# Half-width units, full transposes by twos and a later gather in the experts' loop of a diffusion block kernel

## The chip, the cores and the metric

The kernel runs on one core of a Trainium2 chip. The metric is the device time of one execution in microseconds. Of the kernel before, three runs took 2203.31, 2203.99 and 2204.79 us; their median, 2203.99 us, is the number that a prediction has to be held against. All data are 32-bit floats, in memory and in the matmuls.

## The reference, cut to what matters

Two layers of a hybrid backbone, each with mixers (gated linear attention, delta net, softmax attention) and then a feed-forward part. The feed-forward part of the second layer is a mixture of experts over 256 latent tokens of width 1024, with eight experts of inner width 2816, two of which are chosen for each token. The change touches only this part.

```
def swiglu(h, w_gu, w_down):
    g, u = jnp.split(h @ w_gu, 2, axis=-1)
    return (jax.nn.silu(g) * u) @ w_down

def moe_swiglu(h, w_router, b_router, w_gu, w_down):
    logits = h.astype(F32) @ w_router.astype(F32) + b_router.astype(F32)
    top_v, top_i = lax.top_k(logits, TOP_K)
    top_w = jax.nn.softmax(top_v, axis=-1)
    combine = jnp.sum(jax.nn.one_hot(top_i, N_EXPERTS, dtype=F32) * top_w[..., None], axis=-2)
    y = jnp.zeros(h.shape, F32)
    for e in range(N_EXPERTS):
        y = y + combine[..., e:e + 1] * swiglu(h, w_gu[e], w_down[e]).astype(F32)
    return y.astype(h.dtype)
```

## The kernel before, in words

Every engine has a program of its own, written out by hand in the order in which it runs, and semaphores tie them together; no scheduler moves anything. Weights stream from memory through a ring of 11 blocks of 512 KB each. SyncE issues a load for a block as soon as TensorE has released the block eleven places earlier (the semaphore `ring_free`), and TensorE waits for `ring_full` of a block before it uses it (`block_in`).

An expert takes up to 96 tokens (`SLOTS`), as three groups (`g`) of 32. For each expert TensorE does the following, in this order.

- Gather: 64 matmuls with a one-hot table bring the expert's tokens into `xe`, columns first. They fill PSUM bank 5 (four of the eight column blocks k) and bank 4 (the other four), each of which ScalarE copies out (`gathered`).
- Gate and up products, `gate_up(sb)` for six "supers" sb. Supers 0 to 4 hold 512 inner columns each, as 12 units: a unit is 128 inner columns f for one token group g, gate and up side by side, so 256 moving columns. The array is used in four column strips of 32, and four units run in it at once: that is a round. A wide super has three rounds for each of the eight k and takes eight blocks of the ring. The last super has only 256 inner columns, six units. They are padded with two repeated ones to eight, so two rounds for each k (`moe_rounds`), and four blocks.
- ScalarE takes the silu of the gate half (line 1627), VectorE multiplies it with the up half (line 2187), and the product lies token-major in `mact`. TensorE then turns it (`transposed(sb)`, line 1209): for each round four matmuls against the identity, one for each strip of 32. There are 12 of them for a wide super and 8 for the last one. They fill bank 4 for even supers and bank 5 for odd ones, and ScalarE copies the result to `mactT` (`copy_T`, line 1613).
- Down products: for each of 22 blocks f, 12 matmuls of 256 columns (line 1238). The first of every four f waits until the turned super that it reads has been copied.
- Scatter (line 1152): 24 matmuls in another division of the array (four row strips of 32), issued for the expert before between the steps of super 0; VectorE adds the result to the stream.

A super is turned one super later, behind the products of the next one. Super 4 is turned behind those of super 5, the gather for the next expert follows it directly, then come the down products, and super 5 is turned ahead of down block 10. The trace counts every 32-bit matmul as two instructions with a weight load each, and every `transpose` as one.

## Time and profile before

| | |
|---|---|
| three runs, median | 2203.99 us (2203.31 to 2204.79) |
| the profiled execution: its own time | 2215.16 us |
| the profiled execution: span of the trace | 2213.4 us |
| TensorE busy | 2087.2 us (94%), 26602 matmul instructions |
| VectorE, ScalarE, GpSimd busy | 453.1, 400.9, 159.4 us |
| loaded and stored | 402.98 MB |
| gate and up products, busy time of lines 1181 and 1187 in the experts' part | 448.2 and 47.4 us |
| down products, line 1238 | 232.8 us |

The profiled execution is 11 us longer than the median of the runs that were not profiled. Busy time of an engine is the union of its instructions, so four matmuls that run beside each other in the strips count once. The experts' part takes up the stretch from about 1406 us to 2202 us of the span. "issue" as a releaser means that the engine waited for nothing that the profile shows.

### The profile page before, as it was taken

The page shows a single profiled execution, that of the slowest core. Times are in us where ns is not written, and L with a number is a line of the kernel's source. Part 1 is how long each engine was busy: PE and PEld are TensorE (multiplying, and loading weights), DVE is VectorE, ACT ScalarE, POOL GpSimd, SP SyncE. Part 2 cuts the span into 40 slices and gives each one's busy share as a digit, 9 for nine tenths or more (in the row PEclk, how much of TensorE's full clock was granted, in tenths as well). Part 3 has the DMA queues.
Part 4 walks back from the last instruction along what each step waited for, and adds up shares of the span by engine and source line. Part 5 has one row for each costly group of instructions (what it writes and reads, how often), then busy time and mean ns, then how long its engine had stood idle before and what let it go on. Part 6 is the DMA issues. An engine that isn't in the chain of part 4 may idle for free.

```text
span 2213.4 us, 57553 instructions
## 1 busy us (share of the span) xinstructions
PE 2087.2 (94%) x26602; PEld 1446.8 (65%) x26602; DVE 453.1 (20%) x1051; ACT 400.9 (18%) x912; POOL 159.4 (7%) x234
## 2 busy tenths in 40 slices
PE   6999789899999999999988898999999999999997
PEld 2575458744444444445655587899688898988785
DVE  1056435611000000011554254200000000000000
ACT  3013543312000000001144232450000001000000
POOL 0002036210000000000010450000000000000000
PEclk8999889989999999999998899999999999999998
DMA  9222440062222222222333602499999999999995
GB/s 346 56 69 74 154 153 4 4 178 70 77 78 79 80 77 69 77 73 58 86 91 129 154 4 60 167 351 368 352 359 354 364 335 348 368 348 364 340 362 206
DMA packets 216213, 402.98 MB, mean 182 GB/s; under 512 B 12192, under 2 KB 82848, under 8 KB 215840
## 3 DMA queue, kind: packets, MB, share of 16 engines
q1 hardware_dynamic: 215968, 399.23, 52.8%
q8 instruction: 213, 3.49, 0.6%
q14 instruction: 32, 0.26, 0.0%
HBM read 398.13 MB, written 1.05 MB: 180 GB/s over the span
## 4 chain that ended last, share of the span: by engine, by line
PE 90%; DMA 3%; ACT 3%; DVE 2%; issue 2%; SPq 0%; DVEq 0%; ACTq 0%
PE ps L1181 19%; PE ps L1043 14%; PE ps L1238 10%; PE ps L623 7%; PE ps L1062 7%; PE ps L619 4%; PE ps L1002 4%; DMA ring<-in_w_mod 2%; PE ps L558 2%; PE ps L816 2%; PE ps L1187 2%; PE ps L834 2%; PE ps L827 1%; PE ps L1209 1%; PE ps L574 1%
## 5 line engine op out<-in xcount | busy, mean ns | idle before, releaser
L1181 PE MATMUL ps<-ring,arena 128*32 128x256 f32 x7936 | 448.2, 379 | 1.9 <-issue 1.8
L1181 PEld LDWEIGHTS ps<-ring,arena 128*32 128x32 f32 x7936 | 362.3, 110 | 67.0 <-issue 6.9
L1043 PE MATMUL ps<-aT,ring 128*128 128x512 f32 x704 | 302.7, 593 | 3.4 <-ACT aT L1349 3.4
L1043 PEld LDWEIGHTS ps<-aT,ring 128*128 128x128 f32 x704 | 133.4, 190 | 172.6 <-issue 170.6
L1238 PE MATMUL ps<-ring,arena 128*32 128x256 f32 x4224 | 232.8, 379 | 0.0
L1238 PEld LDWEIGHTS ps<-ring,arena 128*32 128x32 f32 x4224 | 192.8, 110 | 33.7
L623 PE MATMUL ps<-aT,ring 128*128 128x512 f32 (+1 forms) x448 | 171.5, 541 | 6.0 <-ACT aT L1349 5.9
L1062 PE MATMUL ps<-arena,ring 128*128 128x512 f32 x352 | 151.3, 592 | 1.6 <-DVE arena L2079 1.6
L2060 DVE SCALAR_TENSOR_TENSOR hT<-ps,mcol,hT 128x256 f32<-128x256 f32 x104 | 43.6, 478 | 517.4 <-PE ps L1152 316.7
L623 PEld LDWEIGHTS ps<-aT,ring 128*128 128x128 f32 x448 | 85.5, 193 | 89.3 <-issue 81.3
L1062 PEld LDWEIGHTS ps<-arena,ring 128*128 128x128 f32 x352 | 66.8, 190 | 86.1 <-issue 83.7
L2187 DVE TENSOR_TENSOR arena<-arena,ps 128x384 f32<-128x384 f32 (+1 forms) x48 | 25.6, 532 | 421.6 <-ACT arena L1627 421.6
L558 PE MATMUL ps<-ring,par 128*32 128x512 f32 x384 | 70.4, 839 | 31.3 <-DMA ring<-in_w_mod 31.2
L1627 ACT ACTIVATE arena<-ps 128x384 f32<-128x384 f32 (+1 forms) x48 | 22.7, 473 | 425.9 <-PE ps L1181 352.2
L619 PE MATMUL ps<-ring,aT 128*128 128x256 f32 x448 | 98.1, 380 | 0.0
L619 PEld LDWEIGHTS ps<-ring,aT 128*128 128x128 f32 x448 | 84.8, 190 | 15.4 <-issue 4.2
L1002 PE MATMUL ps<-aT,ring 128*128 128x512 f32 (+1 forms) x256 | 86.9, 501 | 0.0
L1002 PEld LDWEIGHTS ps<-aT,ring 128*128 128x128 f32 x256 | 50.1, 197 | 35.4 <-issue 31.8
L2079 DVE TENSOR_TENSOR arena<-arena,ps 128x512 f32<-128x512 f32 x22 | 14.1, 684 | 287.0 <-PE ps L1043 287.0
L1570 ACT ACTIVATE arena<-ps 128x512 f32<-128x512 f32 x22 | 11.9, 594 | 277.0 <-PE ps L1043 277.0
L834 PE MATMUL ps<-arena 64*64 64x64 f32 x1280 | 56.0, 221 | 2.1 <-issue 2.1
L2320 POOL TENSOR_TENSOR arena<-arena,par 128x256 f32<-128x256 f32 x80 | 56.1, 732 | 0.0
(245 smaller groups left out, 2020.9 us busy)
## 6 DMA issues: line engine op xcount, KB each, us to landing
ring<-in_moe_gu SPq DMA_DIRECT2D x352, 512.0 KB, 6.6
ring<-in_moe_down SPq DMA_DIRECT2D x176, 512.0 KB, 6.2
ring<-in_w_mod SPq DMA_DIRECT2D x96, 512.0 KB, 7.0
ring<-in_w_in SPq DMA_DIRECT2D x44, 512.0 KB, 3.8
ring<-in_ffn_gu SPq DMA_DIRECT2D x44, 512.0 KB, 3.5
ring<-in_ffn_down SPq DMA_DIRECT2D x22, 512.0 KB, 3.6
ring<-in_w_out SPq DMA_DIRECT2D x8, 512.0 KB, 12.0
ring<-in_w_out SPq DMA_DIRECT2D x16, 256.0 KB, 11.6
```

Of the source, the lines that this page charges most:

```text
L558: mm = pe.matmul(out[32 * j:32 * j + 32, :], cond[:, 2 * j + kk, :], ring[:, s[j], 512 * kk:512 * kk + 512], start=(kk == 0), stop=(kk == 1))
L619: mm = pe.matmul(ps[bank][:, 256 * t:256 * t + 256], aT[:, k, P * tile:P * tile + P], w[k // 4][:, k % 4, :], start=(k == 0), stop=(k == K ...
L623: mm = pe.matmul(ps[bank][:, t0:TOK], w[k // 4][:, k % 4, P * half:P * half + P], aT[:, k, t0:TOK], start=(k == 0), stop=(k == KD - 1))
L816: mm = pe.matmul(ps[one_][r, HD * h:HD * h + HD], AL[d][k - 2][r, h, :], T[d][r, h, :], start=True, stop=True)
L834: mm = pe.matmul(ps[two][r, HD * h:HD * h + HD], Y[d][r, h, :], U[r, h, :], start=True, stop=True)
L1002: mm = pe.matmul(ps[bank][:, 0:t1 - t0], w[k // 4][:, k % 4, P * half:P * half + P], aT[:, k, t0:t1], start=(k == (4 if i < 2 else 0)), st ...
L1043: mm = pe.matmul(ps[banks[2 * u + x]][:, :], w[:, k4, P * x:P * x + P], aT[:, k, :], start=(k == 0), stop=(k == KD - 1))
L1062: mm = pe.matmul(ps[m][:, :], ring[:, s, P * m:P * m + P], act[:, f, :], start=(f == 0), stop=(f == FC - 1))
L1181: mm = pe.matmul(out, x, ring[:, s[0]:s[0] + 2, c0:c0 + P], start=first, stop=(k == KD - 1), skip_group_check=True)
L1187: mm = pe.matmul(ps[banks[r // 2]][32 * j:32 * j + 32, o + P * u:o + P * u + P], x, ring[:, s[u], c0:c0 + P], start=(first and u == 0), st ...
L1238: mm = pe.matmul(ps[6 + g // 2][32 * j:32 * j + 32, 256 * (g % 2):256 * (g % 2) + 256], mactT[:, SLOTS * f + 32 * g:SLOTS * f + 32 * g + 3 ...
L2320: tt(AL[d][k - 2], AT[d], rep(level_mask(1 - d, k), 1, 4), ALU.mult).then_inc(S["masked"], G.up("masked"))
```

## The change

Four edits, all in the experts' part.

1. The six units of the last super are no longer padded to eight. The first four are a full round; the last two, (f 21, g 1) and (f 21, g 2), are cut into two half units of 64 inner columns each, which makes one round of 128 moving columns (`moe_width`). ScalarE and VectorE handle this half round by an instruction of its own.
2. `transposed` uses one full 128x128 transpose for each full round in place of four strip matmuls. The half round keeps four strip matmuls, now of 64 columns.
3. The supers are turned by twos: 0 and 1 behind super 2, 2 and 3 behind super 4, 4 and 5 ahead of down block 4. ScalarE's copies move with them.
4. The gather for the next expert no longer stands ahead of the down products. Its eight column blocks k are issued one at a time ahead of down blocks 8 to 15, and ScalarE copies them out after the turned supers 4 and 5.

TensorE's program from the last wide super of an expert to the end of its down products, before. L1181 are the gate and up products, L1209 the turns, L1133 the gather, L1238 the down products.

```order
L1181 MATMUL ps<-ring,arena 32x256 x96
L1209 MATMUL ps<-par,arena 32x128 x12
L1181 MATMUL ps<-ring,arena 32x256 x64
L1209 MATMUL ps<-par,arena 32x128 x12
L1133 MATMUL ps<-arena 32x96 x64
L1238 MATMUL ps<-ring,arena 32x256 x120
L1209 MATMUL ps<-par,arena 32x128 x8
L1238 MATMUL ps<-ring,arena 32x256 x144
```

The same place now. L1188 are the gate and up products, L1215 the full transposes, L1221 the half round's, L1138 the gather, L1251 the down products.

```order
L1188 MATMUL ps<-ring,arena 32x256 x96
L1215 MATMUL ps<-par,arena 128x128 x6
L1188 MATMUL ps<-ring,arena 32x256 x4
L1188 MATMUL ps<-ring,arena 32x128 x4
...
L1251 MATMUL ps<-ring,arena 32x256 x48
L1215 MATMUL ps<-par,arena 128x128 x4
L1221 MATMUL ps<-par,arena 32x64 x4
L1251 MATMUL ps<-ring,arena 32x256 x48
L1138 MATMUL ps<-arena 32x96 x8
L1251 MATMUL ps<-ring,arena 32x256 x12
L1138 MATMUL ps<-arena 32x96 x8
```

The pair of L1188 rows with x4 stands eight times, and the pair of L1138 and L1251 goes on until the eighth gather piece. The turn of super 4 and the gather have left the place ahead of the down products.

On ScalarE, at the end of one expert, before: L1627 is the silu, L1613 the copy of a turned super, L1604 the copy of a gathered bank, L1637 the copy of the down products.

```order
L1627 ACTIVATE arena<-ps 128x256
L1613 COPY arena<-ps 128x384
L1604 COPY arena<-ps 128x384 x2
L1613 COPY arena<-ps 128x256
L1637 COPY arena<-ps 128x768
```

Now (L1641 and L1642 the silu, L1626 the copy of a turned super):

```order
L1641 ACTIVATE arena<-ps 128x64
L1642 ACTIVATE arena<-ps 128x128
L1626 COPY arena<-ps 128x384
L1626 COPY arena<-ps 128x192
```

The gathered banks are copied after these two, by L1617. The diff, cut to its core:

```diff
 def moe_rounds(sb):
-    units = [(4 * sb + u // SG, u % SG) for u in range(12 if sb < SUPERS - 1 else 6)]
-    while len(units) % 4:
-        units.append(units[len(units) - 6])
-    return [units[i:i + 4] for i in range(0, len(units), 4)]
+    units = [(4 * sb + u // SG, u % SG, 0) for u in range(12 if sb < SUPERS - 1 else 4)]
+    rounds = [units[i:i + 4] for i in range(0, len(units), 4)]
+    if sb == SUPERS - 1:
+        rounds.append([(FC - 1, g, part) for g in (1, 2) for part in range(2)])
+    return rounds
+
+def moe_width(sb, r):
+    return P // 2 if sb == SUPERS - 1 and r == 1 else P
...
-            def gather(places):
-                for hf in range(2):
-                    bank = 5 - hf
-                    pe.wait_ge(*G.emptied(bank))
-                    for q in range(4):
-                        k = 4 * hf + q
...
+            def gather(places, first=0, last=KD):
+                for k in range(first, last):
+                    bank, q = 5 - k // 4, k % 4
+                    if q == 0:
+                        pe.wait_ge(*G.emptied(bank))
...
                                 if s[1] == s[0] + 1:
-                                    mm = pe.matmul(out, x, ring[:, s[0]:s[0] + 2, c0:c0 + P], start=first,
+                                    mm = pe.matmul(out, x, ring[:, s[0]:s[0] + 2, c0:c0 + w], start=first,
                                                    stop=(k == KD - 1), skip_group_check=True)
...
-                for r in range(len(rounds)):
+                for r in range(len(moe_rounds(sb))):
+                    if moe_width(sb, r) == P:
+                        mm = pe.transpose(ps[bank][:, P * r:P * r + P], mact[:, 3 * sb + r, :], ident)
+                        if r == 0:
+                            pay_all(mm)
+                        continue
                     for j in range(4):
-                        mm = pe.matmul(ps[bank][32 * j:32 * j + 32, P * r:P * r + P],
-                                       mact[:, 3 * sb + r, 32 * j:32 * j + 32], ident, start=True, stop=True)
-                        if r == 0 and j == 0:
-                            pay_all(mm)
+                        part = ident.rearrange("p (g h c) -> p g h c", g=2, h=2)[:, :, j // 2, :]
+                        mm = pe.matmul(ps[bank][32 * j:32 * j + 32, P * r:P * r + 64],
+                                       mact[:, 3 * sb + r, 32 * (j % 2):32 * (j % 2) + 32], part, start=True, stop=True)
...
-                    if sb >= 1:
+                    if sb in (2, 4):
+                        transposed(sb - 2)
                         transposed(sb - 1)
+                for bank in (6, 7):
+                    pe.wait_ge(*G.emptied(bank))
                 if after is not None:
                     pe.wait_ge(S["gm"], G.now("gm"))
-                    gather(after)
-                for bank in (6, 7):
-                    pe.wait_ge(*G.emptied(bank))
                 for f in range(FC):
                     s = block_in()
-                    if f == 10:
+                    if after is not None and 8 <= f < 8 + KD:
+                        gather(after, f - 8, f - 7)
+                    if f == 4:
+                        transposed(SUPERS - 2)
                         transposed(SUPERS - 1)
...
+                copy_T(SUPERS - 2)
+                copy_T(SUPERS - 1)
                 if gathers:
                     gathered()
-                copy_T(SUPERS - 1)
```

## Rows read from the trace of the kernel before

**Rows 1.** The page: busy time by engine (share of the span), instructions.

```profile
PE 2087.2 (94%) x26602; PEld 1446.8 (65%) x26602; DVE 453.1 (20%) x1051; ACT 400.9 (18%) x912; POOL 159.4 (7%) x234
```

**Rows 2.** Waits of TensorE's matmuls, 1425 to 2200 us: total, times, longest.

```profile
PE ps L1133 <- issue: 7.7, 7, 1.7
PE ps L1181 <- issue: 1.8, 4, 0.6
```

**Rows 3.** Waits of the DMA queue, 1320 to 2213 us.

```profile
SPq L437 <- PE ps L1181: 255.2, 127, 6.4
SPq L437 <- PE ps L1238: 179.7, 158, 5.7
```

**Rows 4.** Windows: length, busy PE, PEld, DVE, ACT, POOL, clock, DMA share, GB/s.

```profile
10.00:40.00 30.00, 24.23 (x112) 10.24 (x112) 4.91 (x8) 7.87 (x14) 0.00 (x0) 0.86 1.07 390
1623.00:1721.30 98.30, 97.36 (x2031) 88.11 (x2026) 6.42 (x14) 7.36 (x15) 0.00 (x0) 1.00 0.98 351
2116.70:2160.00 43.30, 42.68 (x883) 37.43 (x877) 2.04 (x4) 3.71 (x8) 0.00 (x0) 1.00 1.04 372
2170.00:2185.00 15.00, 15.00 (x295) 10.38 (x287) 0.00 (x0) 0.37 (x1) 0.00 (x0) 1.00 1.01 389
```

**Rows 5.** Chain of waits, 1605 to 1710 us: start, length, what, instructions.

```profile
1606.94 5.18 PE ps L1181 x96
1612.12 2.80 PE ps L1152 x48
...
1622.93 7.77 PE ps L1181 x144
1630.70 0.66 PE ps L1209 x24
1631.35 10.36 PE ps L1181 x192
...
1650.14 2.62 PE ps L1187 x96
```

**Rows 6.** One line's instructions: the transposes of line 737 (ns, min/median/max).

```profile
L737 PE MATMUL ps<-par,arena x160: 272/273/332, 259.9 to 1210.5; 128*128 128x128 f32 x160
```

**Rows 7.** Timeline of TensorE between 257 and 1190 us: start, length, instructions.

```profile
267.56 0.66 PE L737 MATMUL ps<-par,arena 128*128 128x128 f32 x4
268.14 0.66 PE L749 MATMUL ps<-arena 128*64 128x128 f32 x8
...
1189.27 0.98 PE L737 MATMUL ps<-par,arena 128*128 128x128 f32 x7
```

**Rows 8.** Timeline of TensorE, turn of super 5, 1590.5 to 1591.4 us.

```profile
1590.78 0.62 PE L1209 MATMUL ps<-par,arena 128*32 128x128 f32 x16
1591.21 0.40 PE L1238 MATMUL ps<-ring,arena 128*32 128x256 f32 x4
```

**Rows 9.** Groups by line, 1320 to 2213 us: busy, mean ns, idle before.

```profile
L1181 PEld LDWEIGHTS ps<-ring,arena 128*32 128x32 f32 x7936 | 362.3, 110 | 67.0 <-issue 6.9
L1133 PE MATMUL ps<-arena 128*32 128x96 f32 x1024 | 27.8, 257 | 8.9 <-issue 8.9
```

**Rows 10.** Timeline of all engines, 1572.5 to 1582 us: one gather.

```profile
1574.12 2.08 PE L1133 MATMUL ps<-arena 128*32 128x96 f32 x82
1574.27 0.42 DVE L2187 TENSOR_TENSOR arena<-arena,ps 128x256 f32<-128x256 f32 x1 [6.90 <-ACT arena L1627]
1574.43 0.48 ACT L1613 COPY arena<-ps 128x384 f32<-128x384 f32 x1 [0.27 <-PE ps L1209]
...
1576.98 1.03 PE L1133 MATMUL ps<-arena 128*32 128x96 f32 x40 [0.77 <-issue]
```

**Rows 11.** Timeline of TensorE, 1770 to 1775.5 us: the longest such stop.

```profile
1770.38 2.06 PE L1133 MATMUL ps<-arena 128*32 128x96 f32 x87
1774.17 0.94 PE L1133 MATMUL ps<-arena 128*32 128x96 f32 x35 [1.73 <-issue]
```

**Rows 12.** DMA queues, 1622.93 to 1721.26 us: packets, MB, share.

```profile
q1 hardware_dynamic: 15990, 34.28, 97.3%
q8 instruction: 16, 0.26, 1.1%
```

**Rows 13.** The ring's loads: from issue to landing.

```profile
DMA to landing us min/median/max: 3.4/6.3/15.2
```

More of the change, by code:

```diff
@@ L1121, in scatter_tables @@
                     G.filled(bank, "tables")
-            def gather(places):
-                for hf in range(2):
-                    bank = 5 - hf
-                    pe.wait_ge(*G.emptied(bank))
-                    for q in range(4):
-                        k = 4 * hf + q
-                        for tile in range(2):
-                            for j in range(4):
-                                o = P * k + 32 * j
-                                mm = pe.matmul(ps[bank][32 * j:32 * j + 32, SLOTS * q:SLOTS * q + SLOTS],
-                                               btok[:, tile, o:o + 32], places[:, tile, :],
-                                               start=(tile == 0), stop=(tile == 1), skip_group_check=True)
-                                if q == 0 and tile == 0 and j == 0:
-                                    pay_all(mm)
-                    mm.then_inc(S["xe_psum"], 1)
-                    G.filled(bank, "xe")
+            def gather(places, first=0, last=KD):
[3 more added lines that the diff above has]
+                        pe.wait_ge(*G.emptied(bank))
+                    for tile in range(2):
+                        for j in range(4):
+                            o = P * k + 32 * j
+                            mm = pe.matmul(ps[bank][32 * j:32 * j + 32, SLOTS * q:SLOTS * q + SLOTS],
+                                           btok[:, tile, o:o + 32], places[:, tile, :],
+                                           start=(tile == 0), stop=(tile == 1), skip_group_check=True)
+                            if q == 0 and tile == 0 and j == 0:
+                                pay_all(mm)
+                    if q == 3:
+                        mm.then_inc(S["xe_psum"], 1)
+                        G.filled(bank, "xe")
             def scatter(places, e=None):
@@ L1174, in gate_up @@
                             o = 256 * (r % 2)
-                            for j, (f, g) in enumerate(units):
-                                out = ps[banks[r // 2]][32 * j:32 * j + 32, o:o + 256]
+                            w = moe_width(sb, r)
+                            for j, (f, g, part) in enumerate(units):
+                                out = ps[banks[r // 2]][32 * j:32 * j + 32, o:o + 2 * w]
                                 x = xe[:, k, 32 * g:32 * g + 32]
-                                c0 = (WIDE if not last else 256) * kk + P * (f - 4 * sb)
+                                c0 = (WIDE if not last else 256) * kk + P * (f - 4 * sb) + w * part
                                 first = k == 0 and r % 2 == 0
                                 if s[1] == s[0] + 1:
-                                    mm = pe.matmul(out, x, ring[:, s[0]:s[0] + 2, c0:c0 + P], start=first,
+                                    mm = pe.matmul(out, x, ring[:, s[0]:s[0] + 2, c0:c0 + w], start=first,
                                                    stop=(k == KD - 1), skip_group_check=True)
@@ L1186, in gate_up @@
                                     for u in range(2):
-                                        mm = pe.matmul(ps[banks[r // 2]][32 * j:32 * j + 32, o + P * u:o + P * u + P],
-                                                       x, ring[:, s[u], c0:c0 + P], start=(first and u == 0),
+                                        mm = pe.matmul(ps[banks[r // 2]][32 * j:32 * j + 32, o + w * u:o + w * u + w],
+                                                       x, ring[:, s[u], c0:c0 + w], start=(first and u == 0),
                                                        stop=(k == KD - 1), skip_group_check=True)
@@ L1201, in transposed @@
             def transposed(sb):
-                rounds = moe_rounds(sb)
                 pe.wait_ge(S["mgu_act"], G.at("mgu_act", acts[sb]))
@@ L1610, in copy_T @@
                 def copy_T(sb):
-                    n = len(moe_rounds(sb))
+                    n = sum(moe_width(sb, r) for r in range(len(moe_rounds(sb))))
                     sc.wait_ge(S["aT_psum"], G.next("aT_psum"))
-                    sc.copy(mactT[:, 384 * sb:384 * sb + P * n], ps[4 + sb % 2][:, 0:P * n]).then_inc(
+                    sc.copy(mactT[:, 384 * sb:384 * sb + n], ps[4 + sb % 2][:, 0:n]).then_inc(
                         S["aT_sb"], G.up("aT_sb"))
@@ L1619, in expert @@
                 for sb in range(SUPERS):
-                    n = len(moe_rounds(sb))
+                    n = SG if sb < SUPERS - 1 else 1
                     c0 = 512 * moe_banks(sb)[0]
@@ L1626, in expert @@
                     G.n["mgu_act"] = G.seen("mgu_act") + 1
+                    if sb == SUPERS - 1:
+                        act_(me[:, sb % 2, 1, 0:64], psum[:, c0 + 256:c0 + 320], ACT.Silu)
                     act_(me[:, sb % 2, 0:n, :], gate, ACT.Silu).then_inc(S["mgu_silu"], G.up("mgu_silu"))
-                    if sb >= 1:
+                    if sb in (2, 4):
+                        copy_T(sb - 2)
                         copy_T(sb - 1)
@@ L2186, in expert @@
                     b = me[:, sb % 2, 0:n, :]
+                    if sb == SUPERS - 1:
+                        tt(mact[:, 3 * sb + 1, 0:64], me[:, sb % 2, 1, 0:64], psum[:, c0 + 320:c0 + 384], ALU.mult)
                     tt(mact[:, 3 * sb:3 * sb + n, :], b, gu[:, :, 1, :], ALU.mult).then_inc(
```

4 lines of the change are left out of this document (2 added, 2 removed).

## The prediction, as it was made before the changed kernel ran

> **What bounds the kernel now.** I read the busy times first: TensorE is busy 94% of the span, no other engine above 20% [rows 1]. The change touches only the experts' part, about 1406 to 2202 us, so the next view is a window of one expert's period: 98.30 us, TensorE busy for 97.36 of them at clock 1.00 (the level of 2.4 GHz), the DMA engines at share 0.98 with 351 GB/s [rows 4]. Both look full, and the waits decide between them. In 775 us TensorE's matmuls wait for no load at all; what they wait for is "issue", 7.7 us in the gather and 1.8 us in the gate and up products [rows 2]. The DMA queue does wait for TensorE, 255.2 and 179.7 us at the two main lines [rows 3]. So TensorE's own length sets the period and the loads follow it. The chain of waits gives that length in pieces that can be priced [rows 5]: 144 instructions of 256 columns in 7.77 us, which is 0.432 us for a round of 8 (four strips, two instructions each).
>
> The margin behind it is smaller than that sounds. An expert loads 66 blocks of 524,288 bytes, 34.6 MB. At the 351 GB/s of the window that is 98.6 us, at the 372 GB/s of another stretch [rows 4] 93.0 us, at the 389 to 390 GB/s of the best ones [rows 4] 88.8 us. Any cut below about 93 us an expert could meet the loads.
>
> **Edit 1, half units.** For each of 8 k the last super goes from two rounds of 256 columns to one of 256 and one of 128. The row for 8 instructions of 128 columns in the same strips is the split round: 96 in 2.62 us, 0.218 us for 8 [rows 5]; the turns give the same, 24 in 0.66 us. So 0.432 - 0.218 = 0.214 us is saved 64 times (8 experts by 8 k): 13.7 us. The one thing that could spoil it is the weight loads, since their number stays: they keep their path busy 362.3 us for 7936, 45.7 ns each [rows 9], and 8 at that pace would be 0.365 us, leaving (0.432 - 0.365) x 64 = 4.3 us. I take 13.7, because the split round and the gather (96 columns, still shorter) both run faster than that pace with as many loads. The extra instruction on ScalarE and on VectorE costs nothing: the product of super 5 is wanted at down block 4, after four blocks of 12 matmuls, 3 rounds each, 4 x 1.30 = 5.2 us; silu, multiplication and the two small ones together take well under 2 us by the 0.42 us of one such step [rows 10].
>
> **Edits 2 and 3, transposes.** Before, an expert's turns cost five times 0.655 us (24 instructions) and once 0.43 us (1590.78 to 1591.21) [rows 5, 8], all at full rate: 3.71 us. Now they are three visits. The nearest rows are the transposes of line 737, the same operation between other divisions of the array: four of them, from their start to that of the next form, take 268.14 - 267.56 = 0.58 us, and seven start over 0.98 - 0.27 = 0.71 us, 0.118 us apart [rows 6, 7]. Six would be 0.58 + 2 x 0.118 = 0.82 us. On top comes entering the full array from the strips, which run out of step with each other. For that the scatter is a guide, as it too changes the division: 48 instructions (6 times 0.432 = 2.59 us) take 2.80, 0.21 us more [rows 5]. The 0.58 holds the way out already, so I add 0.15 for the way in: 0.97 us for a pair of supers, against 1.31 before. Third visit: four transposes 0.58, way in 0.15, the half round of 64 columns between its stream (0.11) and a full one (0.218), say 0.16: 0.89 us against 0.655 + 0.43 = 1.09. Saved per expert 0.34 + 0.34 + 0.20 = 0.88 us, in all 7.0 us. The bounds: with no price for entering it is 7.0 + 8 x 0.45 = 10.6 us; if each of the 24 visits costs 0.6 us instead of 0.15, it is 7.0 - 10.8 = -3.8 us, a loss.
>
> The Trainium skill ("TensorEngine Tiling (Array Packing)", section "Key Properties") says that changing the tiling mode drains the array, which speaks against this edit; the 0.21 us of the scatter agrees with a price of that kind, and the transposes must be full ones, as the same page's restrictions exclude 32-bit transpose mode under column tiling.
>
> What is queued behind the later turns is safe: down block 0 needs super 0, turned behind super 2, some 30 us earlier; block 4 needs super 1; super 5's product was priced above; the turned supers 4 and 5 are copied at 0.48 us each [rows 10] and wanted at blocks 16 and 20. The banks 4 and 5 are free when each pair comes. Blocks of the ring are released by the first matmul after a super as before.
>
> **Edit 4, the gather among the down products.** Its 64 matmuls remain and cost the same. What can go is the stop in the middle of it. Of the seven gathers inside the loop each stops once: in one, 82 records run until about 1575.95 and the next starts at 1576.98; in the longest, the pause lasts until 1774.17 [rows 10, 11]. The waits show 7.7 us for seven [rows 2]; since a matmul is drawn 0.25 us long while the next normally starts 0.03 us after it, each hides 0.22 more: 9.2 us. Is it the wait for bank 4, which super 4's turn still held? ScalarE's copy ends at 1574.43 + 0.48 = 1574.91 [rows 10], 2 us ahead of the restart, and the pause varies from 0.9 to 2.0 us though the copy does not. The better reading is the supply of instructions. The instruction queue brought 16 packets in one expert's period [rows 12], which had 2031 + 2026 matmuls and weight loads of TensorE [rows 4]: 254 for each packet. A gather alone is 256 of them and is issued within 2.7 us, where the average packet lasts 98.3 / 16 = 6.1 us. Spread over eight down blocks, a block with its gather piece is 24 + 16 matmuls and as many loads, 80 instructions in 1.30 + 0.33 = 1.63 us, 49 a microsecond against 95 in the gather now. By either reading the stop goes, since bank and instructions are both there in time. I take all 9.2 us; the bounds are 0 (it moves along) and 10 (the 1.8 us at line 1181 partly go too).
>
> The Trainium skill ("Runtime: NRT & Kernel Launch", section "Instruction fetch mechanics") has blocks of 256 instructions fetched ahead and calls their cost mostly hidden; the block size agrees with the 254 above, while the pauses in rows 10 and 11 show, if my reading holds, that it isn't hidden where small matmuls follow each other.
>
> **The loads under a shorter period.** TensorE's period falls by 1.71 + 0.88 + 9.2 / 7 = 3.9 us to 94.4 us. The loads need 93.0 at 372 GB/s. A block lands 6.3 us after its issue (median) [rows 13] and is issued when the one eleven earlier is released, about 10 x 1.30 = 13 us before its use, so some 6 us are in reserve now, and they shrink. I set 2 us in all for times when a late block does stop TensorE.
>
> **The sum.** 13.7 + 7.0 + 9.2 - 2 = 27.9 us. The profiled execution would go from 2215.2 to 2187.3 us. It stands 11 us above the median of the runs, and most of that may lie outside the experts' part; I carry the same difference over: 2203.99 - 27.9 = 2176 us. Its own range: both bounds of edits 1 to 3 are unlikely together, so about 2171 to 2184.
>
> **The rivals.**
>
> The loads become the bound. For it: share 0.98 throughout. Against it: TensorE never waited for them, and three stretches show 372 to 390 GB/s. If the sustained pace is 93 us and its variation costs another 2, the period is 95 to 96.5 us: 1.8 to 3.3 us saved by each of 8 experts, 14 to 26 us, so 2178 to 2190; I call it this case from 2184 up, typically 2187. The Trainium skill ("DMA: Bandwidth & Descriptors", section "Where 436 GB/s comes from") puts memory to SBUF at about 358 GB/s for a core; by that an expert would need 96.6 us and only (98.3 - 96.6) x 8 = 14 us could be saved, 2190 us. The 372 to 390 GB/s of rows 4 are above it.
>
> The stop moves with the gather, or comes back elsewhere (at the split rounds, which issue as densely as the turns). For it: the few waits at line 1181. Against it: the rate of 49 a microsecond. Then 27.9 - 9.2 = 18.7 us are saved: 2185 us.
>
> Nothing changes: the period of 98.3 us was the loads' after all, with the queue's waits for TensorE a mere shift in the ring: 2204 us. Against it stands that TensorE waits for no load.
>
> Slower: the clock. Transposes and shorter rounds leave the array less work, and the granted clock could fall to the lower level of 1.2 GHz within an expert. In the window it is 1.00 although TensorE pauses for up to 2 us in the gather [rows 4, 11]; in the window from 10 to 40 us, with gaps, it is 0.86. At half clock a stretch costs as much again as it holds of work, so the 28 us are used up when more than 28 / 8 = 3.5 us of each expert's work runs at the lower level. With 5 us an expert it is 40 - 28 = 12 us slower, 2216 us.
>
> **How the numbers follow.** As forecast 0.70, the loads 0.14, the stop stays 0.09, nothing 0.03, slower 0.04. The range that leaves out no more than two in ten goes from 2170 (no price for entering the full array) to 2189 (most of the loads' case and the stop's). Within 0.2%, 4.4 us, counts as no change for what a measurement of this kernel can tell. Faster by more than that 0.93, within it 0.03, slower 0.04.
>
> **What would show it.** Right: the last super with 0.65 us for each k in place of 0.864; transposes 0.11 to 0.12 us apart, with a visit of six near 1.0 us; no idle time at the gather's line; an expert's period of 94.4 us; GB/s up to about 366; clock 1.00. Wrong: TensorE waiting for ring loads in each expert (the loads), pauses of 1 to 2 us ending in "issue" at other lines (instructions), a granted clock under 1.00 in the windows (the clock), a half round of 0.3 us or more (weight loads), or a visit of 1.5 us (draining).

## The result, and the profile after

The changed kernel took 2175.69 us (median of four runs, 2173.3 to 2176.23) against 2204.39 us before; the ratio is 0.9867, with a 95% interval of 0.985 to 0.9884. It is 28.7 us faster. A later comparison on one chip, runs of both side by side, gave 2176.65 and 2206.07 us, ratio 0.9869 (0.9847 to 0.9891).

Its profiled execution took 2176.23 us, with a span of 2174.4 us. The page's first line answers to [rows 1]:

```profile
PE 2063.3 (95%) x25706; PEld 1355.7 (62%) x25706; DVE 453.7 (21%) x1059; ACT 398.2 (18%) x920; POOL 159.4 (7%) x234
```

TensorE has 896 matmul instructions fewer than before and as many weight loads fewer: 8 x 112, since an expert's turns went from 136 to 24. The half units left the count as it was and made 512 of them shorter.

The two spans differ by 39.0 us, ten more than the medians. To see where, I measure the experts' part of a trace from the start of the first gather matmul to the start of the last scatter matmul. It went from 793.4 to 761.0 us, so 32.4 us less. The remaining 6.5 us lie in the shared part, which is the same code in both: the first gather begins at 1406.2 us in the one and at 1399.7 in the other. That part varies from one execution to the next; the kernel before, profiled a second time, had its first gather at 1391.8 us and an experts' part of 790.1 us.

Windows of two experts' periods after the change (length, busy PE, PEld, DVE, ACT, POOL, clock, DMA share, GB/s), which answer to [rows 4]:

```profile
1607.77:1701.88 94.11, 94.11 (x1920) 70.51 (x1916) 6.42 (x15) 7.00 (x16) 0.00 (x0) 1.00 1.01 370
1701.88:1796.50 94.62, 94.37 (x1920) 73.97 (x1916) 6.42 (x15) 7.00 (x16) 0.00 (x0) 1.00 1.01 369
```

The period fell from 98.30 us to 94.11 and 94.62, TensorE is busy for all or nearly all of it, the loads come faster (370 GB/s against 351), and the clock is 1.00. The chain of waits over the first of these periods (start, length, what, instructions), to be read beside [rows 5, 8]:

```profile
1625.40 0.81 PE ps L1215 x6
1626.20 7.91 PE ps L1188 x144
1634.11 2.69 PE ps L1194 x96
1636.80 10.36 PE ps L1188 x192
1647.16 0.80 PE ps L1215 x6
1647.96 5.34 PE ps L1188 x128
1653.30 5.23 PE ps L1251 x96
1658.53 0.59 PE ps L1215 x4
1659.12 0.25 PE ps L1221 x8
1659.37 5.18 PE ps L1251 x96
1664.55 0.33 PE ps L1138 x16
1664.88 1.29 PE ps L1251 x24
```

A visit of six transposes lasts 0.80 us to the first matmul behind it, and the way in makes it 0.92 (the last matmul of 256 columns starts 0.310 us before the first transpose, where it starts 0.196 us before its successor of the same form). The last super takes 5.34 us in this chain, 5.22 from its first start to that of the down products, 0.653 us for each k against 0.864. A gather piece costs 0.33 us between two down blocks. There is no piece with "issue" in this period.

The waits of TensorE's matmuls from 1415 to 2170 us (total, times, longest), against [rows 2]:

```profile
PE ps L1138 <- issue: 1.1, 3, 0.6
PE ps L1158 <- issue: 1.0, 1, 1.0
PE ps L1251 <- issue: 0.7, 1, 0.7
```

The gather's 7.7 us are down to 1.1, the 1.8 at the gate and up products are gone, and no matmul of this stretch waits for a load. The one at L1158 is the last scatter, which the kernel before has too. Loads still land in time, at the median 0.3 us later after their issue than before [rows 13]:

```profile
DMA to landing us min/median/max: 3.3/6.6/15.0
```

### The profile page after: what moved, and what is told of

It is laid out like the page before. It is cut to its first block, busy times and chain, and to the rows that moved or that the text cites. A ratio compares the mean times of both kernels' runs of the same rounds, so it can differ in the third digit from the quotient of the medians.

```text
span 2174.4 us, 55769 instructions
## 1 busy us (share of the span) xinstructions
PE 2063.3 (95%) x25706; PEld 1355.7 (62%) x25706; DVE 453.7 (21%) x1059; ACT 398.2 (18%) x920; POOL 159.4 (7%) x234
## 4 chain that ended last, share of the span: by engine, by line
PE 90%; DMA 3%; ACT 3%; DVE 2%; issue 1%; POOL 0%; SPq 0%; DVEq 0%; POOLq 0%; ACTq 0%
PE ps L1188 19%; PE ps L1049 14%; PE ps L1251 11%; PE ps L629 7%; PE ps L1068 7%; PE ps L625 4%; PE ps L1008 4%; PE ps L564 2%; DMA ring<-in_w_mod 2%; PE ps L822 2%; PE ps L1194 2%; PE ps L840 2%; PE ps L833 1%; PE ps L602 1%; PE ps L580 1%
## 5 line engine op out<-in xcount | busy, mean ns | idle before, releaser
L1188 PE MATMUL ps<-ring,arena 128*32 128x256 f32 (+1 forms) x7936 | 427.2, 372 | 0.0
L1188 PEld LDWEIGHTS ps<-ring,arena 128*32 128x32 f32 x7936 | 332.5, 110 | 81.8 <-issue 5.7
L1251 PE MATMUL ps<-ring,arena 128*32 128x256 f32 x4224 | 244.6, 379 | 0.7 <-issue 0.7
L1251 PEld LDWEIGHTS ps<-ring,arena 128*32 128x32 f32 x4224 | 145.3, 110 | 70.8 <-issue 2.1
L1642 ACT ACTIVATE arena<-ps 128x384 f32<-128x384 f32 (+1 forms) x48 | 21.8, 454 | 376.8 <-PE ps L1188 303.0
L1583 ACT ACTIVATE arena<-ps 128x512 f32<-128x512 f32 x22 | 11.9, 594 | 277.0 <-PE ps L1049 277.0
## 6 DMA issues: line engine op xcount, KB each, us to landing
ring<-in_w_out SPq DMA_DIRECT2D x16, 256.0 KB, 10.5
```

The source lines that it names most:

```text
L1188: mm = pe.matmul(out, x, ring[:, s[0]:s[0] + 2, c0:c0 + w], start=first, stop=(k == KD - 1), skip_group_check=True)
L1251: mm = pe.matmul(ps[6 + g // 2][32 * j:32 * j + 32, 256 * (g % 2):256 * (g % 2) + 256], mactT[:, SLOTS * f + 32 * g:SLOTS * f + 32 * g + 3 ...
```

## The experiments

What was left to settle: which edit brought what, whether the stops were a shortage of instructions (theory A) or the wait for bank 4 (theory B), and how far the loads were from being the bound. To compare traces I split each experts' part into its stops and the rest. A stop is where two successive matmuls start over 0.45 us apart (0.05 us is normal and taken off; the last scatter, 1.3 us in all kernels, is left out). The rest is TensorE's own work, with any shorter pauses in it.

| kernel | experts' part, us | stops, us (number) | rest, us | timed ratio (95%) |
|---|---|---|---|---|
| before, first trace | 793.4 | 12.8 (12) | 780.5 | 1 |
| before, second trace | 790.1 | 9.0 (9) | 781.1 | 1 |
| edit 1 alone | 785.5 | 17.7 (12) | 767.8 | 0.9999 (0.9978 to 1.0021) |
| edit 2 alone | 781.3 | 2.4 (3) | 778.9 | 0.9979 (0.996 to 0.9999) |
| edit 3 alone | 793.2 | 11.9 (13) | 781.3 | 1.0024 (1.0004 to 1.0044) |
| edits 2 and 3 | 775.6 | 3.0 (4) | 772.6 | 0.9945 (0.9921 to 0.9969) |
| edit 4 alone | 784.0 | 1.9 (3) | 782.1 | 0.998 (0.9959 to 1.0001) |
| edits 1, 2 and 3 | 777.7 | 17.1 (12) | 760.6 | 0.9951 (0.9935 to 0.9967) |
| all four, gather in one bunch | 775.2 | 11.6 (9) | 763.6 | 0.9912 (0.988 to 0.9944) |
| all four, first trace | 761.0 | 2.7 (4) | 758.3 | 0.9867 (0.985 to 0.9884) |
| all four, second trace | 760.0 | 2.1 (3) | 758.0 | 0.9869 (0.9847 to 0.9891) |

The split is of one execution each; the ratios are of several, in which the shared part varies too, so the two columns agree only roughly. The two traces of before differ by 3.8 us in their stops, so a difference of that size between two single traces says little. A ratio is estimated from all runs of both kernels and is not the quotient of the two medians.

**Before, once more.** No edit.

> The kernel before once more, for a second trace of it: how much of the stops is the same from one execution to the next. Theory A (instruction supply, a delivery that shares the DMA engines with the ring's loads): the stops stand at the same places, in the middle of the seven gathers, and their lengths differ from the first trace by up to a microsecond each; the experts' part (first gather to last scatter) within some 5 us of 793.4 us. Theory B (a wait for bank 4): the lengths repeat, as ScalarE's copy does.

Measured: 2197.39 us in one run, 2203.27 the median of before beside it. The gather stopped seven times again, 6.2 us by its waits against the 7.7 of [rows 2], and single stops differ from the first trace by up to 0.9 us:

```profile
PE ps L1133 <- issue: 6.2, 7, 1.5
```

That is more than ScalarE's copy varies (0.48 us each time), as theory A has it.

**Edit 1 alone.** The last super in rounds of 256 and 128 columns; turns, supers and gather as in the kernel before.

```diff
-    units = [... for u in range(12 if sb < SUPERS - 1 else 6)]   # padded to 8
+    units = [... for u in range(12 if sb < SUPERS - 1 else 4)]   # and a round of 4 half units
```

> Edit 1 alone: the kernel before with the last super's last two units cut into half units, everything else as before. By my sum the last super goes from 0.864 to 0.650 us for each k, 64 times, so 13.5 to 13.7 us less than before, ratio about 0.9938. The gathers still stand ahead of the down products and still stop seven times for 1 to 2 us. Rival, weight loads set the pace of the half round: only 4 us. Rival, the loads of the ring are the bound: little or nothing, with waits of TensorE on the ring.

Measured: 2202.75 us against 2200.89, ratio 0.9999. The rest fell by 12.7 to 13.3 us, as forecast, but the stops grew to 17.7 us. Waits of its matmuls (L1139 is the gather, L1189 the gate and up products):

```profile
PE ps L1139 <- issue: 11.9, 7, 2.6
PE ps L1189 <- issue: 2.4, 4, 1.0
PE ps L1139 <- ACT arena L1626: 0.6, 1, 0.6
```

Seven stops in the gather as before, with 11.9 us in place of the 7.7 of [rows 2]: TensorE came to the gather sooner and stood there longer. In this one trace 5 to 9 us of the 13 came back as stops; by the timed runs nothing of the forecast 13.5 us is left, the interval reaching from 5 us faster to 5 us slower. Only the third line, 0.6 us once, is a wait for ScalarE's copy of super 4.

**Edits 2 and 3 alone.**

```diff
+                    if sb in (2, 4):
+                        transposed(sb - 2)
+                        transposed(sb - 1)
...
+                        mm = pe.transpose(ps[bank][:, P * r:P * r + P], mact[:, 3 * sb + r, :], ident)
```

> Edits 2 and 3 alone: full transposes, supers turned by twos, the gather still ahead of the down products, padded units as before. By the pieces seen in the changed kernel's trace (0.92, 0.92 and about 0.85 us for the three visits against 3.71 us in all before) it is 8 us faster than before. In this kernel bank 4 is free when the gather comes, since super 4 is turned later. Theory A (the gather runs out of instructions): the stop in the middle of the gathers stays, maybe a little shorter with 48 instructions fewer ahead of it, so 8 to 11 us faster. Theory B (the gather waited for bank 4): the stop goes, and 8 + 9 = 17 us are gained.

Measured: 2190.62 us, ratio 0.9945. The experts' part is 14.5 to 17.8 us shorter and no gather stops; TensorE's waits between 1425 and 2165 us, all there are (L1249 are the down products):

```profile
PE ps L1249 <- issue: 1.6, 3, 1.0
```

Taken alone, this is the outcome that I had given to theory B. But the edits took away two things together: the hold on bank 4, and 119 of the 136 matmul instructions of an expert's turns with as many weight loads. The next pair takes them apart.

**Edit 2 alone, edit 3 alone.** The first keeps super 4's turn directly ahead of the gather and its hold on bank 4, with 3 transposes for 24 matmul instructions. The second frees the bank and keeps the strip matmuls.

```diff
 edit 2 alone
+                    if sb >= 1:
+                        transposed(sb - 1)      # each by pe.transpose
 edit 3 alone
+                    if sb in (2, 4):
+                        transposed(sb - 2)
+                        transposed(sb - 1)      # each by four strip matmuls a round
```

> Edit 2 alone: full transposes, but every super turned behind the next one as before, the gather ahead of the down products directly behind the turn of super 4, padded units. Bank 4 is held by the turn of super 4 exactly as in the kernel before, while 24 matmul instructions and as many weight loads ahead of the gather become 3 and 3. Theory B (bank 4): the seven stops stay, 1 to 2 us each. Theory A (instruction supply): they shrink or go. The visits themselves: 0.165 + 0.109 + 0.203 us and 0.114 for the way in, 0.59 us for a visit of three transposes against 0.655, and 0.48 against 0.43 for super 5: 0.3 us an expert, 2 us in all. So 2 us faster by B, 8 to 11 by A.

> Edit 3 alone: supers turned by twos (4 and 5 ahead of down block 4) with strip matmuls as before, the gather ahead of the down products, padded units. The turns cost TensorE the same as before. Both theories let the stops shrink: the 96 instructions of super 4's turn are no longer directly ahead of the gather (A), and bank 4 is free (B). The kernel with edits 2 and 3 had an experts' part of 775.6 us; this one lacks the 8 us of the transposes and should have 783 to 785 us. If the full transposes give nothing by themselves, it has 776.

Measured: edit 2 alone 2199.27 us against 2203.27, ratio 0.9979; edit 3 alone 2207.38 us, ratio 1.0024. Waits of TensorE with edit 2 alone, all there are (L1248 are the down products):

```profile
PE ps L1248 <- issue: 1.4, 3, 1.0
```

and with edit 3 alone (L1137 the gather, L1193 and L1215 split rounds and turns):

```profile
PE ps L1137 <- issue: 6.6, 6, 1.7
PE ps L1193 <- issue: 1.5, 5, 0.5
PE ps L1215 <- issue: 0.7, 1, 0.7
```

With the bank held the gather's stops are gone; with the bank free they are there. Theory B fell. The timeline of one gather with edit 3 alone shows that even the place differs: it stops after 113 matmuls, well inside its second half, for which the bank had been free all along.

```profile
1566.26 2.67 PE L1137 MATMUL ps<-arena 128*32 128x96 f32 x113
...
1570.64 0.52 PE L1137 MATMUL ps<-arena 128*32 128x96 f32 x13 [1.70 <-issue]
```

My expectation for edit 3 was wrong by both theories: the stops did not shrink (11.9 us, between the two traces of before), and the experts' part took 793.2 us in place of 783 to 785. The timed ratio of 1.0024 lies just clear of 1 (1.0004 to 1.0044), so alone this edit gains nothing and may cost a little. Edit 2 alone kept to its price for the visits, the rest fell by 1.6 to 2.2 us of the forecast 2, and its experts' part is 8.8 to 12.1 us shorter, but the timed runs show about 4 us (interval 0.2 to 9 us), less than the 8 to 11 that I had given to theory A.

What all the stops have in common stands in the record of the DMA engines. The instruction queue's packet that began last before TensorE went on began this long before it (from the packets' and the matmuls' start times, minimum, median and maximum over the stops of a trace):

```
before, first trace     2.29  2.40  2.69 us   (12 stops)
before, second trace    2.17  2.36  2.69 us   (9)
edit 3 alone            2.19  2.53  2.67 us   (13)
edit 2 alone            2.23  2.26  2.35 us   (3)
edits 1, 2 and 3        2.34  2.51  2.60 us   (12)
all four                2.48  2.57  2.59 us   (4)
```

So TensorE goes on when a packet of instructions has come, 2.2 to 2.7 us after it began, wherever the stop lies. The Trainium skill ("Runtime: NRT & Kernel Launch", section "Instruction fetch mechanics") calls the cost of going from one block of instructions to the next mostly hidden; of these traces, before, edit 3 alone and edits 1, 2 and 3 show 9 to 17.1 us of it in the open, edit 2 alone and the changed kernel 2.4 and 2.7 us.

The traces show the place of the stops too. Count TensorE's matmuls, weight loads and semaphore waits from the start of the first gather on. Every stop of the traces in this list ends at an instruction whose number leaves 191 when divided by 256, whatever line it belongs to. Over all kernels of the table it is 83 of 84 stops; the one besides is in edit 1 alone and is the wait for ScalarE's copy. Call these places marks. The instruction queue brings one packet for each stretch between two marks (128 in the experts' part of before, 121 in the changed kernel). Taken in order, in the listed traces, a packet begins at most 0.8 us ahead of the moment at which TensorE passes the mark before, at most 4.4 us after it, 2.0 to 2.4 us after it at the median, and TensorE never passes the next mark less than 2.17 us after the packet began. An estimate from these figures: at the median delay 256 instructions can't be passed in less than 2.0 + 2.2 = 4.2 to 2.4 + 2.7 = 5.1 us, and a gather alone issues as many in 2.7 us. This is what the shortage consists of.

It also limits what the pair of edits 2 and 3 shows, since taking instructions out moves all that follows against the marks. In before, 173 to 191 of the 256 matmuls and weight loads of a gather lie between two marks, with the dense turn directly ahead of them; with edit 3 alone it is 222 to 246. With edit 2 alone the first gather of the loop is cut into 127 and 129, and the larger part grows to 219 by the last. The bank is ruled out by the pair. How much of the missing stops is due to fewer instructions, and how much to where the marks fall, was not separated.

**Edit 4 alone, and its bunch.** The gather in eight pieces in the kernel before; and the changed kernel with its gather in one bunch ahead of down block 8.

```diff
 bunch
-                    if after is not None and 8 <= f < 8 + KD:
-                        gather(after, f - 8, f - 7)
+                    if after is not None and f == 8:
+                        gather(after)
```

> Edit 4 alone: the gather in eight pieces ahead of down blocks 8 to 15, strip matmuls for the turns one super at a time as before (super 5 is turned ahead of block 4), padded units as before. Both theories A and B: the seven stops of 1 to 2 us go, 9 us faster than before (ratio 0.996). If the stops merely moved: no gain, with pauses ending in issue at the down products.

> The changed kernel with its gather in one bunch of 64 matmuls ahead of down block 8 in place of eight pieces. The banks are as free as in the changed kernel. Theory A (instruction supply): the stops of about 1 to 2 us come back, seven times, some 5 to 9 us slower than the changed kernel, 2181 to 2185 us, with pauses in the middle of the gather. Theory B (bank 4): no stop, 2176 us. Piecewise issue itself costs or gains nothing by either.

Measured: edit 4 alone 2195.84 us, ratio 0.998; its experts' part is 784.0 us, 6 to 9 us shorter, with 1.9 us of stops. The gather's stops are gone (L1188 and L1194 are gate and up products), though the timed runs show 5 us by the medians where 9 were forecast, and their interval just reaches 1:

```profile
PE ps L1188 <- issue: 0.8, 2, 0.5
PE ps L1194 <- issue: 0.2, 1, 0.2
```

The bunch: 2183.96 us, ratio 0.9912, between the changed kernel and before; its interval (0.988 to 0.9944) just overlaps the changed kernel's, so that it is slower rests on the traces. Waits of TensorE in the bunch kernel:

```profile
PE ps L1251 <- issue: 4.9, 4, 2.3
PE ps L1138 <- issue: 4.0, 3, 2.3
```

The stops are back, although bank 4 is free, more than half of the time not in the gather but in the down products behind it. This is theory A's outcome. As in all other kernels these stops lie at the marks. The rest is 5 us longer than in the changed kernel; shorter pauses, below 0.45 us, may be in it, which I did not follow up.

**The changed kernel without edit 4.** The gather ahead of the down products, everything else as changed.

```diff
                 if after is not None:
                     pe.wait_ge(S["gm"], G.now("gm"))
+                    gather(after)
```

> The changed kernel once more, beside the kernel before on the same chip: ratio 0.987 again if the first result holds (28 us of 2204), the experts' part within 3 us of 761.0 us.

> The changed kernel without edit 4: half units, full transposes by twos, but the gather in one bunch ahead of the down products. Edit 4 alone was worth 9.4 us, yet full transposes alone already took the stops away. Theory A (instruction supply, one budget for all edits): few stops are left for edit 4 to remove; the kernel with edits 2 and 3 had 775.6 us in the experts' part, less 13.5 us for the half units is 762, plus 2 to 5 us since the denser last super stands directly ahead of the gather: 764 to 767 us, 3 to 6 us slower than the changed kernel. If the edits added up independently it would be 9 us slower, 770 us.

Measured: 2194.27 us against 2176.65 for the changed kernel and 2206.07 before, on the same chip; ratio to before 0.9951 (0.9935 to 0.9967). The second trace of the changed kernel came as expected (760.0 us). Without edit 4 it is 17.6 us slower, not the 3 to 6 us that I expected of theory A nor the 9 of independent edits. Waits of TensorE without edit 4 (L1138 the gather, L1250 the down products):

```profile
PE ps L1250 <- issue: 7.5, 4, 2.6
PE ps L1138 <- issue: 6.2, 6, 2.0
PE ps L1188 <- issue: 0.5, 2, 0.3
```

and one gather of it:

```profile
1558.92 1.32 PE L1138 MATMUL ps<-arena 128*32 128x96 f32 x53
1560.76 1.76 PE L1138 MATMUL ps<-arena 128*32 128x96 f32 x74 [0.52 <-issue]
...
1562.44 3.03 PE L1250 MATMUL ps<-ring,arena 128*32 128x256 f32 x49
1567.02 1.29 PE L1250 MATMUL ps<-ring,arena 128*32 128x256 f32 x20 [1.54 <-issue]
```

Here the shortage reaches past the gather: a second stop follows 3 us into the down products. The last super and the gather behind it are 256 + 256 matmuls and weight loads. With the padded units they are issued in 6.9 + 2.7 = 9.6 us, with the half units in 5.2 + 2.7 = 7.9 us. With the padded units the rest of this kernel (772.6) carries 3.0 us of stops, with the half units (760.6) 17.1: the 12.0 us that the half units save are lost again whole. Theory A was right in kind; my price for it was far too mild.

**How near the loads are.** Less work for TensorE with the same loads (this kernel leaves out most of one token group's down products); and the same work with fewer blocks of the ring in use. One run of each.

```diff
 fewer down products
-                    for g in range(SG):
+                    for g in range(2 if 0 < f < FC - 1 else SG):
 eight blocks
-                    sp.wait_ge(S["ring_free"], G.at("ring_free", n - RING + 1))
+                    ahead = 8 if G.turn is None and 222 <= n < 750 else RING
+                    sp.wait_ge(S["ring_free"], G.at("ring_free", n - ahead + 1))
```

> The changed kernel, but the down products of the third token group only for the first and the last of the 22 blocks (part of the computation is left out): 20 x 0.432 = 8.6 us less of TensorE for each expert, loads unchanged. TensorE alone would need 94.1 - 8.6 = 85.5 us an expert. If the loads can follow at 390 GB/s (88.7 us), the period is about 89 us; at the 372 GB/s of the longer stretches it is 93 us; at the 358 GB/s rule it is 96.6 us, no shorter than now. TensorE should show waits for the ring, and the landing rate then is the loads' own pace.

> The changed kernel with only 8 blocks of the ring in use in the experts' part: a load waits for the block eight places earlier in place of eleven. In the changed kernel a block lands 6.5 us (median) before its use, 2.9 us at the least; three blocks of about 1.43 us less leave 2.2 us at the median and below nothing at the least. If the reserve is what hides the loads' unevenness, TensorE now waits for the ring in most experts and the time is 5 to 20 us longer. If the loads were far from the bound, nothing changes.

Measured, fewer down products: 2142.43 us; the six inner periods are 89.5 to 90.5 us, 90.1 on average, where TensorE alone would need 85.5. The window over six periods, and the longest waits of TensorE:

```profile
1490.00:2030.00 540.00, 523.86 (x10517) 374.13 (x10511) 38.50 (x90) 41.92 (x96) 0.00 (x0) 1.00 1.04 388
```

```profile
PE ps L1188 <- DMA ring<-in_moe_gu: 6.5, 6, 1.4
PE ps L1251 <- issue: 6.1, 7, 1.2
PE ps L1188 <- issue: 2.2, 3, 1.1
PE ps L1138 <- issue: 2.2, 3, 1.3
```

The loads went at 388 GB/s over 540 us, and TensorE did wait for them. But it waited longer for instructions, 10.5 us in these lines; of the 30.1 us of stops in this experts' part 15.2 lie at the marks. So the period of 90.1 us is what loads and instructions together allow, and the loads alone may be able to do more. The changed kernel, at 94.1 to 94.8 us in most periods, is 4 us above it: its margin to the loads is at least that. The packets of instructions also begin later here, 3.6 us after the mark before at the median in place of 2.0 to 2.4.

With eight blocks in use: 2184.66 us in one run, 8 us above the median of the changed kernel beside it, whose own runs reach 2182.34; experts' part 767.9 against 760.0 us, with 7.9 us of stops against 2.1. The wait for the ring, and one such place:

```profile
PE ps L1189 <- DMA ring<-in_moe_gu: 3.2, 6, 1.3
```

```profile
1627.88 1.50 PE L1189 MATMUL ps<-ring,arena 128*32 128x256 f32 x24 [1.26 <-DMA ring<-in_moe_gu]
```

So without three of the eleven blocks TensorE waits for loads, as expected: the reserve is real, and it is not large.

**A step further.** Supers 0 to 3 turned in one visit behind super 4, and the gather in sixteen pieces of four matmuls ahead of down blocks 5 to 20.

```diff
-                    if sb in (2, 4):
-                        transposed(sb - 2)
-                        transposed(sb - 1)
+                    if sb == 4:
+                        for b in range(4):
+                            transposed(b)          # banks 4, 5, 6, 7
...
-                    if after is not None and 8 <= f < 8 + KD:
-                        gather(after, f - 8, f - 7)
+                    if after is not None and 5 <= f < 5 + 2 * KD:
+                        gather(after, (f - 5) // 2, (f - 5) // 2 + 1, ((f - 5) % 2,))
```

> A further step from the changed kernel: supers 0 to 3 are turned in one visit behind super 4 (into banks 4, 5, 6 and 7), and the gather goes in sixteen pieces of four matmuls ahead of down blocks 5 to 20. One visit fewer saves a way in and out, 0.114 + 0.203 - 0.109 + 0.056 = 0.26 us an expert, 2 us; the thinner spread may take away the last pauses of about 2 us in all. 2 to 4 us faster than the changed kernel. Rival: the twelve transposes in a row and their four copies bring a new pause, no gain or slower.

Measured: 2174.09 us against 2176.65 for the changed kernel and 2206.07 before, ratio to before 0.9849 (0.9828 to 0.9871). The experts' part is 758.8 us, with 1.2 us of stops and a rest of 757.5. That is the forecast's size (2.6 us by the medians), but the interval overlaps the changed kernel's 0.9869 (0.9847 to 0.9891), so it is faster than before and not told apart from the changed kernel.

## Why the prediction was right, and where its steps were not

The forecast was 2176 us and the time 2175.69. By its own steps:

- *What bounds the kernel.* TensorE's length, with the loads close behind. Right: no matmul of the changed kernel waits for a load in the experts' part, and the loads of an expert have gone through in 90.1 us where TensorE had less to do. The pace of 388 GB/s bears out the short stretches of [rows 4], not the 351 GB/s of the period, which was only what TensorE took. The Trainium skill ("DMA: Bandwidth & Descriptors", section "Where 436 GB/s comes from") has about 358 GB/s for one core from memory; the trace with fewer down products shows 388 on this single core.
- *Edit 1, 13.7 us.* In TensorE's work it is 8 x (6.91 - 5.22) = 13.5 us, and 12 to 13 us in the pairs of kernels with and without it. But the step "saved 64 times" stands only if something gives the instructions time to come. In the kernel without edit 4 the saved time came back whole as stops; with edit 1 alone 5 to 9 us of it did in the trace, and the timed runs show no gain. The weight loads did not matter: 0.653 us for each k is a full and a half round at the columns' pace.
- *Edits 2 and 3, 7.0 us.* The rest fell by 7.9 to 8.5 us in the kernel with only these two (780.5 and 781.1 to 772.6). By the pieces: before 3.71 us an expert, now 0.92 + 0.92 + 0.84 = 2.68, saved 1.03 x 8 = 8.2 us. The term was a little too small, in the price of entering the full array: 0.11 us in place of 0.15. What I missed is the larger effect of edit 2: with 3 matmul instructions in place of 24 for each full super most of the stops went (12.8 and 9.0 us to 2.4), by the fewer instructions, by the shift against the marks, or by both.
- *Edit 4, 9.2 us.* The stops fell from 12.8 to 2.7 us between the two first traces, and from 9.0 to 2.1 between the second ones, and edit 4 alone brought them to 1.9. The reading of the stop as a shortage of instructions held, and the wait for bank 4 is ruled out, as the prediction had it. But the average of 254 instructions for each packet and the rates of 49 and 95 a microsecond were not yet the mechanism: what counts is how long TensorE takes from one mark to the next against 2.0 to 2.4 us until a packet begins and 2.2 to 2.7 us more. The failed step is to treat the stop as a term of its own: the kernel with edit 2 alone loses its stops too, so beside edits 2 and 3 nothing of 9.2 us was left for edit 4 to take; and what it really does in the changed kernel is to keep edit 1's gain, 17.6 us by the runs. The sum came out because I had set the gain of edit 1 in full, which needs edit 4, and the stops once, which several edits could have removed.
- *Loads under a shorter period, 2 us.* None was paid. The reserve shrank (from its landing to the first matmul that reads it, a block was there 6.8 us ahead at the median and 3.4 at the least, and then 6.1 and 2.6) and still covered all.
- *The 11 us between the profiled execution and the median.* Some 7 of them lie in the shared part, as supposed: the first gather begins at 1406.2 us in that trace and at 1391.8 to 1403.4 us in the thirteen other traces of this case, at the median 1399.3 us.

In the profile the tests named in the prediction read: 0.653 us for each k; transposes 0.109 us apart and a visit of six 0.92 us; period 94.1 to 94.8 us, once 95.8; 370 GB/s; clock 1.00. The gather was not quite without idle time (1.1 us).

Of the rivals, the loads as the bound did not come; the margin is at least 4 us an expert. "The stop moves" came true in the bunch kernel and without edit 4, not in the changed kernel. The granted clock stayed at 1.00 in the windows of the experts' periods.

Summed over the traces: 13.5 + 8.2 + 10.1 (stops) = 31.8 us, against 32.4 in the experts' part of the first pair and 30.1 of the second. The timed medians give 28.7 and 29.4. The sum of the prediction was 27.9: turns and stops were priced 1.2 and 0.9 us too low and 2 us were set aside for loads that cost nothing, while the timed runs show 2 to 3 us less than the traces' sum. That the time was met within 0.3 us is luck; that it lay within a few us is not.

## What to carry to other kernels

Count instructions as well as columns: a stretch of small matmuls, each with its weight load, can run out of instructions, and time saved just ahead of such a stretch is then lost in it. Look for pauses that end in "issue", count the instructions between them, and see whether they stand a fixed number apart (here multiples of 256) and whether each ends the same time after a packet of the instruction queue began: one trace is enough for that. When you then change the number of instructions, mind that all that follows shifts against the marks; spreading a dense stretch over several of them is what helped here. A neighbouring wait that would also explain them (here the bank) needs its own test in which it alone is taken away. When several edits draw on one supply, price them together, since alone one may bring nothing and another may bring all.

## What the runs showed that I had not expected

- Shortening the work ahead of the gather by 1.7 us an expert lengthened the stops by as much as it saved: 17.1 us of stops against 3.0.
- A packet of 256 of TensorE's instructions let it go on 2.2 to 2.7 us after the packet began, in the listed traces without exception, with the ring's loads at 350 to 370 GB/s beside it. No packet there began more than 0.8 us before TensorE had passed the mark ahead of its stretch, so it always comes late. Whether the rest of the delay (a median of 2.0 to 2.4 us, and 3.6 with the loads at 388 GB/s) is time among the ring's loads was not tested.
- The loads held 388 GB/s over 540 us on this core once TensorE had less to do.
